# Attention in a hybrid trunk: the coming step's scores placed behind a head's first turned block

## The chip, the cores and the metric

The kernel runs on one core of one Trainium2 chip. The metric is the time of one execution on the device in microseconds (us). The median of three runs is 1386.56 us (1386.48 to 1388.01). A profile is one execution taken by the hardware profiler; its times count from the first instruction of the span.

The engines are named as the profile names them: PE is TensorE, DVE is VectorE, ACT is ScalarE, POOL is GpSimd, SP is SyncE, which issues DMAs. Each engine runs its own instructions in the order in which the program writes them, and waits at semaphores that other engines raise.

## The reference

One layer: RMSNorm, attention and a pooling mixer side by side, merged by gates, a projection, then an MLP. All of the change lies in the attention. For every tile of 128 queries and each of 2 groups of 4 heads it takes three softmaxes over scores with a linear distance penalty, and adds three products with values:

```python
s_c = einsum(qs, k_cmp) - slopes * dist_c     # 63 compressed keys
s_s = einsum(qs, k_g)   - slopes * dist_s     # selected blocks: all blocks up to the query here
s_w = einsum(qs, k_w)   - slopes * dist_w     # window of 512 + 128 keys
o = g[0] * softmax(s_c) @ v_cmp + g[1] * softmax(s_s) @ v_g + g[2] * softmax(s_w) @ v_w
```

With 1024 tokens there are 16 blocks of 64, and the top 16 are selected, so the second branch is plain causal attention.

## The kernel before

The program is written out by hand, engine by engine (`nc.tensor`, `nc.vector`, `nc.scalar` and so on); no scheduler moves anything. The order of the work is the order of the loops in each engine's function.

**Numbers in two parts.** A float32 factor is kept as a high part (fp32r, what PE multiplies) and a low part (the number less its high part). ACT writes high parts with a copy, DVE writes low parts with a subtraction, and a product is the sum of high and low products.

**Steps, heads, blocks.** The attention has NIT = 16 steps, counted 0 to 15: for each of the two groups the query tiles in the order 7, 1, 6, 2, 5, 3, 4, 0. Step 0 is tile 7, step 1 tile 1, step 8 tile 7 of the second group. A step has four heads, r = 0 to 3, called head one to four here. Tile i has i+1 key blocks of the selected branch, up to 5 of the window and one compressed block; `chunk` (L409) deals the blocks of a step out to its four head slots. Large tiles (even steps) have 11 to 14 blocks, 2 to 4 in a slot; small tiles (odd steps) have 3 to 9, none to 3 in a slot.

**A pipeline over two steps.** While the blocks of a step are multiplied with values, the scores and softmax weights of the next, the coming, step are made, one head in each head slot:

- PE `scores` (L2517) writes the coming tile's scores of one head to psU: the selected branch to psS0, window and compressed to psS1. Each has one buffer, so it waits until DVE has read the head before (`m_slc`, `m_win`).
- DVE `maxima` (L1821) reads both, adds the distance penalty, writes rows to SBUF (prob) and takes row maxima; its last instruction is nb (L1860).
- ACT `exponentials` (L1205), three for a head (selected, window, compressed), need nb.
- DVE `weights` (L1862) needs the exponentials' sums: a reciprocal (L1869), the gate, and three scalings (L1872, L1874). A head's weights are done in the next head slot; in the last slot those of head three and of head four.
- PE `turn` (L2543): four transposes (L2550) bring one block's rows of four heads into psX[0] or psX[1] in turn. It waits until DVE has done the low part of the block two before it (`pt_lo`), and at a step's first block for all weights of the step (`p_ready`).
- ACT `prob_hi` (L1217, L1221) and DVE `prob_lo` (L1878, L1886) write that block's high part (pth) and low part (ptl).
- PE `high_product` (L2557, L2565) and `low_product` (L2568, L2571) add it to psX[2], one and two blocks later. The compressed block is the last of a step: its low part lies in the other half of pth, and its one product (L2578, `last_products`) waits for that low part.

**The gates' projection fills PE.** Between these, PE does a projection in 16 parts per step (`gates`, L2580): three matmuls of 512 columns each (L2280 to L2282) into psX[3]. Four parts fall to each head slot. The first eight are one half of the tokens, the next eight the other; after each half ACT reads the bank (`gate_hi`, L1230, L1235), and the other half's first part, in head three, waits for that (`z_ready`).

**The second head's extra.** In head two ACT also writes the high part of the query tile two steps on (`query_hi`, L1124) as soon as its DMA has landed, ahead of the head's first block, and DVE its low part (`query_lo`, L1667) behind the maxima.

**Order in a head slot, before.** PE: scores of the coming tile, then the blocks; behind the first of them stand the low and high products of the blocks before. DVE: maxima, then first low part, weights of the head before, and the other low parts. Only in head one of even steps the first low part stands inside the maxima. ACT: high part and exponential in turn, one by one; in head one of even steps two high parts come first. When head four has four blocks (steps 0 and 8), DVE does the coming step's last weights ahead of the fourth low part (`own`, L1920).

Of the kernel before, what the change touches and what calls it, by code (L numbers as in the profile page):

```python
# [16 lines left out]
def hybrid_trunk(nc, x, norm1_g, w_in, cmp_pe, cmp_w1, cmp_w2, w_attn_proj, w_pool, pool_scale,  # L17
# [75 lines left out]
    with ctx:  # L93
# [58 lines left out]
        NIT = len(ITER)  # L152
# [889 lines left out]
        def _(act):  # L1042
# [204 lines left out]
            for it in range(NIT):  # L1247
                for r in range(GR):
                    if r == 0 and 1 <= it <= Z_STEPS:
                        gate_hi(it, 1)  # L1250
                        if GATE_LEAD[it]:
                            out_half(it - 1)
                    if r == 0 and it < Z_STEPS:
                        split_hi(NZ + it + 2, (NZ + it) % 2, raw_need(NZ + it + 2))
                    if r == 2 and it < Z_STEPS:
                        gate_hi(it + 1, 0)
                    if r == 1 and it + 2 < NIT:
                        query_hi(it + 2)

                    todo = chunk(it, r)  # L1260
                    early = 1 if r == 0 and it % 2 == 0 and len(todo) > 1 else 0
                    if early:
                        prob_hi(todo[0][0], todo[0][1])
                    for k in range(max(len(todo) - early, 3)):
                        if k + early < len(todo):
                            prob_hi(todo[k + early][0], todo[k + early][1])
                        if k < 3 and it + 1 < NIT:
                            exponentials(it + 1, r, k)
                    if it == NIT - 1 and r == 0:
                        split_hi(N3, N3 % 2, raw_need(N3))  # L1270
                    if it == NIT - 1 and r == 1:
                        act.wait_ge(s_win, GR * NIT)
                        part_hi(yhi[:, 0:2, 0:HALF], yraw[:, 0:2, 0:HALF])
                    if it == NIT - 1 and r == GR - 1:
                        part_hi(yhi[:, 2:4, 0:HALF], yraw[:, 2:4, 0:HALF])
                if it == Z_STEPS:
                    gate_hi(it + 1, 0)
                if it + 1 == NIT or not GATE_LEAD[it + 1]:
                    out_half(it)
# [246 lines left out]
        def _(dve):  # L1526
# [378 lines left out]
            for it in range(NIT):  # L1905
                for r in range(GR):
# [4 lines left out]
                    if early:  # L1911
                        maxima_selected(it + 1, r)
                        prob_lo(todo[0][0], todo[0][1])
                        maxima_local(it + 1, r)
                    elif it + 1 < NIT:
                        maxima(it + 1, r)
                    if r == 1 and it + 2 < NIT:
                        query_lo(it + 2)
# [358 lines left out]
        def _(pe):  # L2277
# [325 lines left out]
            for it in range(NIT):  # L2603
                recent = []
                for r in range(GR):
                    if it + 1 < NIT:
                        scores(it + 1, r)
                    if r == 0 and it and GATE_LEAD[it]:
                        last_products(it - 1)
                    todo = chunk(it, r)  # L2610
                    q, g0, g1 = gate_share(it, r)
                    if it == r == 0:
                        lead = 3
# [9 lines left out]
                    for k, (B, kind, kb) in enumerate(todo):  # L2623
                        turn(it, B, kind, kb)
                        if len(recent) > 1:
                            low_product(it, *recent[-2])
                        gates(q, share[2 * k], share[2 * k + 1])
                        if recent:
                            high_product(it, *recent[-1])
                        recent.append((B, kind, kb))  # L2630
                        gates(q, share[2 * k + 1], share[2 * k + 2])
                if it + 1 == NIT or not GATE_LEAD[it + 1]:
                    last_products(it)
# [296 lines left out]
```

## Time and profile before

| | |
|---|---|
| median of 3 runs | 1386.56 us |
| the profiled execution | 1386.47 us |
| its span | 1384.7 us |
| PE busy | 1374.4 us, 99% of the span |
| DVE busy | 1039.8 us, 75% |
| ACT busy | 740.9 us, 54% |
| POOL busy | 207.9 us, 15% |
| mean granted clock of TensorE | 0.999 |

Matmuls are pipelined and their ends in the profile are modelled: a matmul of 512 columns is drawn with 0.39 us while the next one starts about 0.23 us after it. So the starts tell PE's pace, and its busy share does not tell how much it waits. Of DVE and ACT too the next row often starts up to 0.1 us before the drawn end of the row ahead. In the timeline a row is: start in us, duration in us, engine, line, operation, what it writes and reads, shapes; brackets give idle time before it and who ended it.

### The profile page before, as it was taken

What the parts mean: (1) busy time and instruction counts of PE and PEld (TensorE: products, weight loads), DVE (VectorE), ACT (ScalarE), POOL (GpSimd) and SP (SyncE); (2) the same over time, 40 slices, a digit from 0 to 9 for tenths busy, and PEclk for the clock granted to TensorE, in tenths of its full rate; (3) what the DMA queues carried; (4) which work ended last, traced back from release to release, by engine and by line L of the source; (5) the groups of instructions that cost most, each with busy time, mean ns of one, the idle gap of its engine ahead of it and who ended that gap; (6) DMA issues with size and microseconds to landing.
All of it is one profiled execution on the core that took longest, in us unless ns stands there. A gap on an engine that the chain in (4) does not pass through costs nothing.

```text
span 1384.7 us, 19115 instructions
## 1 busy us (share of the span) xinstructions
PE 1374.4 (99%) x6581; PEld 1138.0 (82%) x6581; DVE 1039.8 (75%) x2050; ACT 740.9 (54%) x1436; POOL 207.9 (15%) x203
## 2 busy tenths in 40 slices
PE   9999999999999999999999999999999999999998
PEld 7788778888888888788888888888888888888887
DVE  6977487888788888856568877778695968777664
ACT  6433446676666666622235655545464646555454
POOL 5133100101010100000230030212213040302100
PEclk9999999999999999999999999999999999999999
DMA  6446531222222121754222184654639192836553
GB/s 223 124 151 182 159 92 51 65 62 65 62 66 61 45 63 54 236 182 151 76 94 89 47 149 94 126 111 86 135 83 162 50 167 58 153 91 132 96 168 122
DMA packets 162141, 151.75 MB, mean 110 GB/s; under 512 B 12691, under 2 KB 125127, under 8 KB 162048
## 3 DMA queue, kind: packets, MB, share of 16 engines
q1 hardware_dynamic: 145920, 121.20, 28.8%
q0 software_dynamic: 16128, 29.37, 14.5%
q8 instruction: 51, 0.84, 0.2%
q14 instruction: 42, 0.34, 0.1%
HBM read 94.43 MB, written 56.10 MB: 109 GB/s over the span
## 4 chain that ended last, share of the span: by engine, by line
PE 96%; DVE 2%; ACT 1%; issue 1%; DMA 0%; SPq 0%; POOL 0%; ACTq 0%; DVEq 0%; POOLq 0%
PE psU L2280 5%; PE psU L2281 5%; PE psU L2282 5%; PE psX L2550 4%; PE psU L2733 4%; PE psU L2735 4%; PE psU L2734 4%; PE psX L2280 4%; PE psX L2281 4%; PE psX L2282 4%; PE psU L2770 4%; PE psU L2772 4%; PE psU L2771 4%; PE psX L2733 3%; PE psX L2735 3%; PE psX L2734 3%
## 5 line engine op out<-in xcount | busy, mean ns | idle before, releaser
L1038 POOL DMA_DIRECT2D residual_scratch<-csum x112 | 98.3, 914 | 482.4 <-DVE csum L2165 410.3
L1988 DVE TENSOR_TENSOR ring_lo<-raw,ring_hi 128x512 fp32r<-128x512 f32 x150 | 103.2, 688 | 65.5 <-ACT ring_hi L1333 65.5
L1221 ACT ACTIVATE pth<-psX 128x512 fp32r<-128x512 f32 x148 | 88.1, 595 | 73.1 <-PE psX L2550 72.6
L1333 ACT ACTIVATE ring_hi<-raw 128x512 fp32r<-128x512 f32 x150 | 92.6, 624 | 64.0 <-PE psU L2772 23.3
L1886 DVE TENSOR_TENSOR ptl<-psX,pth 128x512 fp32r<-128x512 f32 x132 | 90.6, 689 | 28.8 <-ACT pth L1221 27.7
L1213 ACT ACTIVATE prob<-prob,nb 128x640 f32<-128x640 f32 (+7 forms) x128 | 93.5, 731 | 26.9 <-DVE nb L1860 26.7
L2280 PE MATMUL psX<-ahi,whi 128*128 128x512 f32 x256 | 103.2, 403 | 0.0
L2281 PE MATMUL psX<-alo,whi 128*128 128x512 f32 x256 | 100.9, 394 | 0.0
L2282 PE MATMUL psX<-ahi,wlo 128*128 128x512 f32 x256 | 100.5, 392 | 0.0
L2550 PE MATMUL psX<-ident,prob 128*128 128x128 f32 x592 | 89.5, 274 | 0.8 <-DVE prob L1874 0.5
L1010 POOL TENSOR_TENSOR wlo<-wraw,whi 128x1024 fp32r<-128x1024 f32 x14 | 33.6, 2402 | 330.6 <-DVE prob L1874 330.6
L2550 PEld LDWEIGHTS psX<-ident,prob 128*128 128x128 f32 x592 | 69.3, 140 | 15.7 <-DVE ptl L1886 2.6
L2280 PE MATMUL psU<-ahi,whi 128*128 128x512 f32 x184 | 72.0, 392 | 0.0
L2282 PE MATMUL psU<-ahi,wlo 128*128 128x512 f32 x184 | 71.6, 389 | 0.0
L2281 PE MATMUL psU<-alo,whi 128*128 128x512 f32 x184 | 71.6, 389 | 0.0
L1408 ACT ACTIVATE csum<-psU 128x512 f32<-128x512 f32 x84 | 49.2, 596 | 39.1 <-PE psU L2772 31.4
L1414 ACT ACTIVATE csum<-csum 128x512 f32<-128x512 f32 x64 | 40.4, 631 | 49.9 <-DVE csum L2122 49.9
L1841 DVE CUSTOM_DVE_ANT_0 prob<-psU,T 128x1024 f32<-128x1024 f32 (+7 forms) x64 | 48.1, 752 | 22.9 <-PE psU L2529 22.7
L1988 DVE TENSOR_TENSOR ring_lo<-t,ring_hi 128x512 fp32r<-128x512 f32 x60 | 41.2, 687 | 31.4 <-ACT ring_hi L1333 31.4
L1872 DVE TENSOR_SCALAR prob<-prob,rs 128x640 f32<-128x640 f32 (+7 forms) x128 | 57.6, 493 | 2.3
L2282 PEld LDWEIGHTS psX<-ahi,wlo 128*128 128x128 f32 x256 | 48.1, 188 | 11.2
L1333 ACT ACTIVATE ring_hi<-t 128x512 fp32r<-128x512 f32 x60 | 37.7, 629 | 35.6 <-DVE t L2001 21.4
(374 smaller groups left out, 4043.5 us busy)
## 6 DMA issues: line engine op xcount, KB each, us to landing
raw<-in_w_ff_dram SPq DMA_DIRECT2D x120, 256.0 KB, 4.4
residual_scratch<-csum POOLq DMA_DIRECT2D x112, 256.0 KB, 5.9
wraw<-in_w_in_dram SPq DMA_DIRECT2D x21, 512.0 KB, 4.1
gate_scratch<-zst SPq DMA_DIRECT2D x32, 256.0 KB, 3.1
mg<-gate_scratch SPq DMA_DIRECT2D x16, 512.0 KB, 3.4
proj_scratch<-stage SPq DMA_DIRECT2D x30, 256.0 KB, 2.0
duo_w<-in_w_in_dram SPq DMA_DIRECT2D x20, 256.0 KB, 4.9
xt<-in_x_dram SPq DMA_DIRECT2D x8, 512.0 KB, 6.9
```

What stands on the lines that cost most here:

```text
L1038: pool.dma_start(resid[rows, cols], sums[b][e][:], accum_op=ALU.add).then_inc(added[b][e], 16)
L1213: nc.scalar.activation(cols, cols, ACT.Exp, scale=2.0 ** -(g * GR + r + 1), bias=nb[:, it % 2, r, b:b + 1], accum_out=esum[:, it % 2, r, b ...
L1333: nc.scalar.activation(weights_of(g)[0], raw_of(g), ACT.Copy).then_inc(w_hi, 1)
L1886: nc.vector.tensor_tensor(dst[part, B % 2], psX[part, B % 2], pth[part, B % 2].bitcast(f32), ALU.subtract).then_inc(pt_lo, 1)
L1988: nc.vector.tensor_tensor(lo, raw_of(g), hi.bitcast(f32), ALU.subtract).then_inc(w_lo, 1)
L2280: nc.tensor.matmul(ps, whi[:, slot, w], hi[:, k, cols], start=start, stop=False)
L2281: nc.tensor.matmul(ps, whi[:, slot, w], lo[:, k, cols], start=False, stop=False)
L2282: return nc.tensor.matmul(ps, wlo[:, slot, w], hi[:, k, cols], start=False, stop=stop)
L2550: last = nc.tensor.transpose(psX[:, B % 2, r * P:(r + 1) * P], PB[it % 2][:, r, col:col + P], ident[:])
L2733: nc.tensor.matmul(ps, hi[:, k], a, start=first and k == 0, stop=False, skip_group_check=more)
L2734: nc.tensor.matmul(ps, hi[:, k], b, start=False, stop=False, skip_group_check=more)
L2735: last = nc.tensor.matmul(ps, lo[:, k], a, start=False, stop=k == HK - 1, skip_group_check=more)
```

## The change

It applies to heads two to four (r = 1 to 3) when the head has more than one block and the step is not the last. On PE the scores of the coming tile go from the front of the head slot to behind its first turned block and the low and high product that follow. On DVE the first block's low part goes ahead of the maxima. On ACT the first two high parts go ahead of the first exponential, as in head one of even steps. 36 of the 64 head slots change.

```diff
@@ ACT
-                    early = 1 if r == 0 and it % 2 == 0 and len(todo) > 1 else 0
+                    early = 1 if (r or it % 2 == 0) and len(todo) > 1 else 0
                     if early:
                         prob_hi(todo[0][0], todo[0][1])
                     for k in range(max(len(todo) - early, 3)):
@@ DVE
                     elif it + 1 < NIT:
+                        if r and len(todo) > 1:
+                            early = 1
+                            prob_lo(todo[0][0], todo[0][1])
                         maxima(it + 1, r)
@@ PE
-                    if it + 1 < NIT:
+                    todo = chunk(it, r)
+                    late = r and len(todo) > 1 and it + 1 < NIT
+                    if it + 1 < NIT and not late:
                         scores(it + 1, r)
                     if r == 0 and it and GATE_LEAD[it]:
                         last_products(it - 1)
-                    todo = chunk(it, r)
...
                         recent.append((B, kind, kb))
+                        if late and k == 0:
+                            scores(it + 1, r)
                         gates(q, share[2 * k + 1], share[2 * k + 2])
```

On DVE, step 2, head two: L1886 is a block's low part, L1860 the end of the maxima, L1669 the query's low part, L1869 to L1874 the weights of head one. Before:

```order
L1860 TENSOR_SCALAR nb<-mx 128x3
L1669 TENSOR_TENSOR ql<-qraw,qh 128x512
L1886 TENSOR_TENSOR ptl<-psX,pth 128x512
L1869 RECIPROCAL rs<-esum 128x3
L1870 TENSOR_TENSOR rs<-gates,rs 128x3
L1872 TENSOR_SCALAR prob_78<-prob_78,rs 128x384 x2
L1874 TENSOR_SCALAR prob_78<-kC,rs 128x128
L1886 TENSOR_TENSOR ptl<-psX,pth 128x512 x2
```

After, from the last low parts of head one (two of the three in the first row) to those of head two (the last row holds two of head two and the first of head three):

```order
L1886 TENSOR_TENSOR ptl<-psX,pth 128x512 x3
L1841 ISA prob_78,mx<-psU,T_71 128x384
L1841 ISA mx 128x1
L1852 ISA prob_78,mx<-psU,TW 128x384
L1852 ISA mx 128x1
L1856 ISA kC,mx<-psU,TC 128x64
L1856 ISA mx 128x1
L1860 TENSOR_SCALAR nb<-mx 128x3
L1669 TENSOR_TENSOR ql<-qraw,qh 128x512
L1869 RECIPROCAL rs<-esum 128x3
L1870 TENSOR_TENSOR rs<-gates,rs 128x3
L1872 TENSOR_SCALAR prob_78<-prob_78,rs 128x384 x2
```

The head's first low part moved from between the query's low part and the weights to ahead of the whole maxima.

On ACT, step 0, head four, of four blocks: L1221 is a block's high part, L1213 an exponential (the one of kC is the compressed branch), L1228 belongs to the end of the step. Before:

```order
L1221 ACTIVATE pth<-psX 128x512
L1213 ACTIVATE prob_78,esum<-prob_78,nb 128x256
L1221 ACTIVATE pth<-psX 128x512
L1213 ACTIVATE prob_78,esum<-prob_78,nb 128x256
L1221 ACTIVATE pth<-psX 128x512
L1213 ACTIVATE kC,esum<-kC,nb 128x64
L1221 ACTIVATE pth<-psX 128x512
L1228 ACTIVATE otmp<-psX 64x512
```

After:

```order
L1221 ACTIVATE pth<-psX 128x512 x2
L1213 ACTIVATE prob_78,esum<-prob_78,nb 128x256
L1221 ACTIVATE pth<-psX 128x512
L1213 ACTIVATE prob_78,esum<-prob_78,nb 128x256
L1221 ACTIVATE pth<-psX 128x512
L1213 ACTIVATE kC,esum<-kC,nb 128x64
L1228 ACTIVATE otmp<-psX 64x512
```

The last exponential stood ahead of the last high part and now stands behind it.

On PE, step 1, head three (the lines of the new program are three higher): L2528 to L2541 are scores, L2550 a transpose, L2571 a low and L2565 a high product, L2280 to L2282 a part of the gates. Before, with what each waits for:

```order
L2540 MATMUL psU<-kW,qh 128x192
L2541 MATMUL psU<-kW,ql 128x192
L2550 MATMUL psX<-ident,prob_78 128x128 [waits pt_lo]
L2550 MATMUL psX<-ident,prob_78 128x128 x3
L2571 MATMUL psX<-ptl,vS 128x512 [waits pt_lo]
L2280 MATMUL psX<-ahi,whi 128x512 [waits z_ready]
L2281 MATMUL psX<-alo,whi 128x512
L2282 MATMUL psX<-ahi,wlo 128x512
L2565 MATMUL psX<-pth,vS 128x512 [waits pt_hi]
```

After:

```order
L2553 MATMUL psX<-ident,prob_78 128x128 [waits pt_lo]
L2553 MATMUL psX<-ident,prob_78 128x128 x3
L2574 MATMUL psX<-ptl,vS 128x512 [waits pt_lo]
L2283 MATMUL psX<-ahi,whi 128x512 [waits z_ready]
L2284 MATMUL psX<-alo,whi 128x512
L2285 MATMUL psX<-ahi,wlo 128x512
L2568 MATMUL psX<-pth,vS 128x512 [waits pt_hi]
L2531 MATMUL psU<-kS,qh 128x512 [waits m_slc]
L2532 MATMUL psU<-kS,ql 128x512
```

The eight score matmuls, which stood ahead of the transposes, now stand behind the high product; with them gone from the front, the waits for `pt_lo` and `z_ready` come earlier in the slot.

## Rows read from the trace of the kernel before

**Rows 1.** Page, part 4: the chain that ended last, shares by engine

```profile
PE 96%; DVE 2%; ACT 1%; issue 1%; DMA 0%; SPq 0%; POOL 0%; ACTq 0%; DVEq 0%; POOLq 0%
```

**Rows 2.** Windows view, attention stretch: us, each engine's busy us, granted clock, DMA

```profile
188.00:568.00 380.00, 378.53 (x2064) 317.22 (x2063) 310.57 (x949) 254.41 (x611) 33.63 (x14) 1.00 0.22 65
```

**Rows 3.** Timeline of TensorE, step 1, third head: start us, us, engine, line, op

```profile
241.37 0.39 PE L2528 MATMUL psU<-kS,qh 128*128 128x512 f32 x1
...
242.84 0.60 PE L2550 MATMUL psX<-ident,prob 128*128 128x128 f32 x4
...
243.51 0.39 PE L2280 MATMUL psX<-ahi,whi 128*128 128x512 f32 x1
```

**Rows 4.** Timeline of ScalarE, second heads of steps 2, 4 and 10

```profile
260.88 0.63 ACT L1128 ACTIVATE qh<-qraw 128x512 fp32r<-128x512 f32 x1 [0.79 <-DMA qraw<-proj_scratch]
261.42 0.58 ACT L1221 ACTIVATE pth<-psX 128x512 fp32r<-128x512 f32 x1
...
309.92 0.58 ACT L1221 ACTIVATE pth<-psX 128x512 fp32r<-128x512 f32 x1
...
450.89 0.58 ACT L1221 ACTIVATE pth<-psX 128x512 fp32r<-128x512 f32 x1
```

**Rows 5.** Timeline of VectorE, step 10, second head

```profile
450.18 0.55 DVE L1841 CUSTOM_DVE_ANT_0 prob<-psU,T 128x384 f32<-128x384 f32 x1
...
451.47 0.68 DVE L1669 TENSOR_TENSOR ql<-qraw,qh 128x512 fp32r<-128x512 f32 x1
452.07 0.68 DVE L1886 TENSOR_TENSOR ptl<-psX,pth 128x512 fp32r<-128x512 f32 x1
452.67 0.17 DVE L1869 RECIPROCAL rs<-esum 128x3 f32<-128x3 f32 x1
...
453.93 1.28 DVE L1886 TENSOR_TENSOR ptl<-psX,pth 128x512 fp32r<-128x512 f32 x2
```

**Rows 6.** Timeline of TensorE, first score matmul of head three, steps 2, 4, 10

```profile
265.25 0.34 PE L2528 MATMUL psU<-kS,qh 128*128 128x384 f32 x1
...
314.35 0.40 PE L2528 MATMUL psU<-kS,qh 128*128 128x512 f32 x1
...
455.24 0.34 PE L2528 MATMUL psU<-kS,qh 128*128 128x384 f32 x1
```

**Rows 7.** Timeline of VectorE, step 4, second head

```profile
309.10 0.68 DVE L1841 CUSTOM_DVE_ANT_0 prob<-psU,T 128x512 f32<-128x512 f32 x1
...
310.66 0.69 DVE L1669 TENSOR_TENSOR ql<-qraw,qh 128x512 fp32r<-128x512 f32 x1
...
311.86 0.17 DVE L1869 RECIPROCAL rs<-esum 128x3 f32<-128x3 f32 x1
...
313.25 1.28 DVE L1886 TENSOR_TENSOR ptl<-psX,pth 128x512 fp32r<-128x512 f32 x2
```

**Rows 8.** Timeline of ScalarE, end of step 0

```profile
228.72 0.34 ACT L1213 ACTIVATE kC<-kC,nb 128x64 f32<-128x64 f32 x1
228.96 0.19 ACT L1213 ACTIVATION_READ_ACCUMULATOR kC<-kC,nb 128x1 f32 x1
229.83 0.60 ACT L1221 ACTIVATE pth<-psX 128x512 fp32r<-128x512 f32 x1 [0.69 <-PE psX L2550]
```

**Rows 9.** Timeline of VectorE, end of step 0

```profile
229.46 0.17 DVE L1869 RECIPROCAL rs<-esum 128x3 f32<-128x3 f32 x1
...
230.70 0.69 DVE L1886 TENSOR_TENSOR pth<-psX,pth 64x512 fp32r<-64x512 f32 x1
```

**Rows 10.** Timeline of TensorE, last product of step 0

```profile
231.45 0.50 PE L2578 MATMUL psX<-pth,vC 128*128 128x512 f32 x1 [0.26 <-DVE pth L1886]
```

**Rows 11.** Timeline of ScalarE, step 1, second head into third

```profile
241.87 0.57 ACT L1235 ACTIVATE zst<-psX 128x512 f32<-128x512 f32 x1
```

**Rows 12.** Timeline of ScalarE, an exponential of step 13's last head

```profile
540.75 0.82 ACT L1213 ACTIVATE prob<-prob,nb 128x640 f32<-128x640 f32 x1
```

**Rows 13.** Timeline of TensorE, first transposes of step 14

```profile
543.70 0.66 PE L2550 MATMUL psX<-ident,prob 128*128 128x128 f32 x4
```

## The prediction

> **What bounds the kernel now.** I read the page's chain first: TensorE (PE) holds 96% of the work that ended last [rows 1]. Then the windows view over the attention stretch, where the whole edit lies: from 188 to 568 us PE is busy for 378.53 of 380 us at a granted clock of 1.00 [rows 2]. Since the ends of matmuls are modelled, a short wait can hide inside a busy row, so I went on by starts in the timeline: four transposes and a low product take 0.67 us from start to start (242.84 to 243.51) [rows 3]. Such distances repeat, and the places where one is longer are few. So PE sets the pace, each step's PE work is the same before and after, and the edit can act only through waits: those it takes from PE and those it gives. The last view was the timeline of VectorE (DVE) and ScalarE (ACT), since both run their rows in the written order, and a row that waits holds all behind it.
>
> **What the change does, part by part.** It adds and removes no instruction. Of 64 head slots, 36 move: heads two to four wherever the head has at least two blocks. Nothing changes on SyncE or GpSimd, and no DMA is issued elsewhere, though the splits on GpSimd that wait for a head's weights start as much later as those.
>
> On PE the scores step behind the head's first turned block, the low and high products that belong there and, with two blocks in the head, one gate product. The matmuls are the same ones, so in themselves they cost nothing. What can cost is the wait of the first turned block: it needs the low part of the block two before it, and until now the scores lay ahead of it and gave that low part time.
>
> On DVE the first low part goes ahead of the head's maxima. It waits for the high part on ACT; while DVE waits there, maxima, weights and every later low part of the head stand behind it. On ACT the first two high parts go ahead of the head's first exponential, and the last exponential now stands behind the last high part of a four-block head.
>
> *Term 1, second head into third, steps 0, 2, 4, 10, 12.* In the second head of a step ACT does the high part of a new query tile first, so the first high part is late. In step 10 it starts at 450.89 and takes 0.58, so it ends at 451.47 [rows 4]. Before, DVE had done the maxima by then (from 450.18). Now everything comes after: low part 0.60 (452.07 to 452.67), maxima 1.29 (450.18 to 451.47), the query's low part 0.60 (451.47 to 452.07), weights 1.26 (452.67 to 453.93), second low part 0.68 [rows 5]. That is 4.43 us, so the second low part ends at 455.90. Head three used to begin with its scores at 455.24 [rows 6]; it now begins there with a block that needs this low part: a wait of 0.7 us. In step 2 the query comes late from its DMA (260.88), the first high part ends at 262.00 [rows 4], the second low part at 266.43, and PE is ready at 265.25 [rows 6]: 1.2 us. In step 4 the high part ends at 310.50 [rows 4]; maxima take 1.56 and weights 1.39 there [rows 7], the other rows as above, in all 4.83: 315.33 against 314.35 [rows 6], 1.0 us. Step 12 repeats step 4: 1.0. Step 0, with the shortest rows, I put at 0.2; steps 6, 8 and 14 have slack. Sum 4.1 us.
>
> *Term 2, the ends of steps 0 and 8.* Their last head has four blocks, and DVE does the weights of the coming step ahead of the last low part. Those weights wait for the last exponential. It ran at 228.72, ahead of the last high part [rows 8], and the weights went at 229.46 [rows 9]. Now it comes behind that high part, 229.83 to 230.43. Exponential with its read-out 0.43 (228.72 to 229.15): 230.86. Weights 1.24, low part 0.69 [rows 9]: 232.8. The step's last product, which waits for it, went at 231.45 [rows 10]: 1.3 us later, and nothing on PE can be done meanwhile. Twice: 2.6.
>
> *Term 3, the third head of steps 1 and 9.* Scores took 241.37 to 242.84 there [rows 3]. With them gone from the front, the first gate product of the head's half follows after 0.67 us, at 242.04. It needs its PSUM bank read out by ACT, which goes on from 241.87 for 0.57, to 242.44 [rows 11]: 0.4 us, twice 0.8.
>
> *Term 4, the ends of steps 5 and 13.* The last head has two blocks, and now all three exponentials stand behind the second high part, where one stood ahead. That makes the head's weights later by one exponential, 0.82 us [rows 12]. In step 13 the next step's first block starts as soon as these weights are there, at 543.70 [rows 13]: 0.8. Step 5 has some slack, I take 0.4. Sum 1.2.
>
> *Term 5.* Step 14, where little gate work is left to cover anything: 0.3.
>
> *Together* 4.1 + 2.6 + 0.8 + 1.2 + 0.3 = 9.0 us. No row shows these waits themselves, so each is bounded: from below at or under zero where another queue was the later one anyway (terms 1, 3 and 4 could fall to a third, and a wait of the third block on the first low part could go, 0.1 to 0.3 us in a step), from above by PE standing in every moved head for the 0.7 us of step 10. I take the values worked out, as each lies beside the rows of its own place. Sum by the lower ends: +3. The profiled execution took 1386.47 us (span 1384.70 and 1.77 around it), 0.09 under the median of the runs shown: 1386.5 + 9.0 = **1395.5 us**.
>
> **A rule weighed.** The row says: the granted clock is 1.00, the upper of its two levels (2.4 GHz), over the whole stretch, although PE stood for 1.5 us in it [rows 2]. The Trainium skill, "TensorE: Matmul & The Clock Gate", section "HAM oscillation — how this bites in real kernels", says that a PE which idles while it waits can be gated down to half rate, so that the work behind the wait runs cold. By that rule the new waits would cost more than themselves; the last rival prices it. So far the trace speaks for the sum without it.
>
> **Rivals.**
> - *The slack absorbs it; no change.* If DVE and ACT make up in the next head what they lose, or the terms are half of what I think and old waits go in turn, the time is 1386 to 1389. For it: PE has short waits now and in most moved heads the low part that the turned block needs ends over 1 us ahead. Against it: terms 2 and 3 are fixed by the order of rows and have no slack to draw on.
> - *Not slower, but faster: low parts first free the turned blocks' buffer.* Place: the third block of each moved head, which waits for the first block's low part; that low part no longer stands behind maxima. It decides if the first high part is early, so that DVE need not wait for it, and if the weights still end before the step does. Price: no more than the time in which PE stands today. By the records that is 380 - 378.53 = 1.5 us [rows 2], with what modelled ends hide perhaps 3: 1383.5 us. Against it: the high part is late in five second heads [rows 4].
> - *PE stands in every moved head.* If DVE, whose every row in a head now hangs on the first high part, never catches up, each of the 36 moved heads pays what step 10 pays: 36 x 0.7 = 25 us, 1411.5. Against it: in heads three and four ACT has no query to do first.
> - *The clock falls behind the new waits.* The transposes and the low product behind each of some nine waits then run at 1.2 instead of 2.4 GHz, 0.67 us more each [rows 3]: 6 us on top, 1401.5. Against it: the clock of [rows 2]. This is the rule above made into a price.
>
> **How the numbers follow.** The forecast, with its own range of 1390 to 1402, has a chance of 0.73. No change has 0.11, faster 0.05, every moved head 0.08, the clock 0.03. What a measurement of this kernel can tell from no change is about 0.2%, 2.8 us. Slower by more than that is the sum of the forecast, the moved heads and the clock: 0.84; within it 0.11; faster 0.05. The range that should hold eight in ten leaves out the faster case and most of the two others' ends: 1389.5 to 1403.
>
> **What would show it.** In the profile after, the attention stretch is about 9 us longer and everything after it as long as now. PE's idle time there rises from 1.5 us to several, put down to low parts at the transposes and at the last product. Term 1 is right if in step 2 the first low part of head two comes ahead of the maxima, DVE idle before it, and PE waits at head three's first transposes; term 2, if the last product of step 0 waits over 1 us on a low part that follows weights; term 3, if the gate product in head three of step 1 waits for the read-out of its bank; term 4, if the first transposes of step 14 wait 0.8 us longer for weights. The forecast is wrong if the stretch is not longer, or if the waits lie in heads three and four themselves.

## The result and the profile after

The changed kernel takes 1399.16 us (median of 4 runs, 1398.63 to 1399.65) beside 1386.52 us for the kernel before on the same chip (4 runs, 1386.44 to 1388.01): a ratio of 1.0091, 95% interval 1.0079 to 1.0103. It is 12.6 us slower; the forecast was 9.0 us slower, with a range that reached to 1403. The profiled span is 1397.2 us against 1384.7, 12.5 longer, and by the starts on TensorE (PE) all of it, 12.46 us, lies between the first head of step 0 and the end of step 15.

The page's chain by engine, of the kernel after, answers to [rows 1]:

```profile
PE 90%; DVE 4%; ACT 3%; issue 1%; DMA 0%; SPq 0%; POOL 0%; ACTq 0%; DVEq 0%; POOLq 0%
```

PE still holds most of it, but VectorE (DVE) and ScalarE (ACT) have gone from 3% together to 7%. The windows view of the same stretch of work, now 12.5 us longer, answers to [rows 2]; columns as there:

```profile
188.00:580.50 392.50, 383.00 (x2064) 315.63 (x2063) 308.31 (x949) 250.50 (x611) 33.53 (x14) 1.00 0.21 62
```

As many matmuls, and PE idle for 392.50 - 383.00 = 9.5 us where it was 1.5. That is 8.0 us more, while the stretch grew by 12.5: the other 4.5 us lie inside rows that count as busy, since the ends of matmuls are modelled. The granted clock stayed at 1.00, the upper level, through all these waits. What PE waits for there (us in total, times, the longest), of the kernel after:

```profile
PE psX L2581 <- DVE pth L1886: 3.4, 3, 1.6
PE psX L2553 <- DVE ptl L1886: 2.9, 4, 1.0
PE psX L2283 <- ACT zst L1235: 2.2, 4, 1.2
PE psX L2553 <- DVE prob L1874: 0.5, 1, 0.5
```

PE's lines moved by 3: L2553 are the transposes, L2581 the last product of a step, L2283 a gate product, L2531 a score. By the timeline the first group is the ends of steps 0 and 8 (term 2) and a short wait at the end of step 14; the second the third heads of steps 2, 4, 10 and 12 (term 1). The third holds two kinds: the third heads of steps 1 and 9 (term 3, 1.21 and 0.29), and the first heads of steps 6 and 14 (0.33 each), where the prediction had no such wait. DVE's own waits in the same stretch show what the order did to it:

```profile
DVE ptl L1886 <- ACT pth L1221: 57.0, 68, 2.2
DVE prob L1841 <- PE psU L2532: 9.1, 10, 1.5
```

Before, these two read 27.7 us in 47 waits and 22.7 in 31. DVE waits less for scores and twice as long for ACT's high parts, with the maxima, the weights and the later low parts queued behind that wait.

Since idle time tells only part, I measured by starts: from the first PE row of a head slot to that of the next, after less before, summed by the terms of the prediction (all numbers us):

| place | forecast | measured |
|---|---|---|
| T1: head two into three, steps 0, 2, 4, 10, 12 | 4.1 | 0.31 + 0.84 + 0.92 + 0.73 + 0.92 = 3.7 |
| T2: ends of steps 0 and 8 | 2.6 | 1.33 + 1.35 = 2.7 |
| T3: third heads of steps 1 and 9 | 0.8 | 1.51 + 0.57 = 2.1 |
| T4: first heads of steps 6 and 14 | 1.2 | 0.58 + 1.01 = 1.6 |
| T5: later heads of step 14 | 0.3 | 0.2 |
| first heads of steps 4 and 12 | none | 0.32 + 0.32 = 0.6 |
| all other slots | none | 1.5, none above 0.21 |
| sum | 9.0 | 12.5 |

Term 1 in step 2, DVE in the second head (the rows that answer to [rows 5] and [rows 7]):

```profile
264.62 0.69 DVE L1886 TENSOR_TENSOR ptl<-psX,pth 128x512 fp32r<-128x512 f32 x1 [1.72 <-ACT pth L1221]
265.23 0.55 DVE L1841 CUSTOM_DVE_ANT_0 prob<-psU,T 128x384 f32<-128x384 f32 x1
...
266.52 0.68 DVE L1669 TENSOR_TENSOR ql<-qraw,qh 128x512 fp32r<-128x512 f32 x1
267.12 0.17 DVE L1869 RECIPROCAL rs<-esum 128x3 f32<-128x3 f32 x1
...
268.38 1.28 DVE L1886 TENSOR_TENSOR ptl<-psX,pth 128x512 fp32r<-128x512 f32 x2
```

and PE at the first transposes of head three, where [rows 6] has a score:

```profile
269.12 0.66 PE L2553 MATMUL psX<-ident,prob 128*128 128x128 f32 x4 [1.02 <-DVE ptl L1886]
```

DVE stands 1.72 us for the first high part, then does everything of the prediction's list one after the other; the second low part is the first of the last row's two, and PE goes at 269.12, while the other of the two still runs. The forecast for this wait was 1.2, it is 1.02. Part of the difference is the query's DMA: ACT waited 0.36 us for it in this profile, 0.79 in that of the kernel before [rows 4].

Term 2, the end of step 0: ACT, DVE and PE, which answer to [rows 8], [rows 9] and [rows 10].

```profile
230.04 0.60 ACT L1221 ACTIVATE pth<-psX 128x512 fp32r<-128x512 f32 x1 [0.52 <-PE psX L2553]
230.53 0.34 ACT L1213 ACTIVATE kC<-kC,nb 128x64 f32<-128x64 f32 x1
```

```profile
230.99 0.18 DVE L1869 RECIPROCAL rs<-esum 128x3 f32<-128x3 f32 x1 [1.24 <-ACT kC L1213]
...
232.25 0.69 DVE L1886 TENSOR_TENSOR pth<-psX,pth 64x512 fp32r<-64x512 f32 x1
```

```profile
233.00 0.50 PE L2581 MATMUL psX<-pth,vC 128*128 128x512 f32 x1 [1.60 <-DVE pth L1886]
```

The last exponential now follows the fourth high part, the weights follow the exponential, the fourth low part the weights, and PE stands 1.60 us where it stood 0.26.

Term 3, step 1: PE in head three (answers to [rows 3]) and ACT (answers to [rows 11]).

```profile
242.88 0.60 PE L2553 MATMUL psX<-ident,prob 128*128 128x128 f32 x4
243.24 0.48 PE L2574 MATMUL psX<-ptl,vS 128*128 128x512 f32 x1
244.93 0.50 PE L2283 MATMUL psX<-ahi,whi 128*128 128x512 f32 x1 [1.21 <-ACT zst L1235]
```

```profile
241.12 0.63 ACT L1128 ACTIVATE qh<-qraw 128x512 fp32r<-128x512 f32 x1 [1.86 <-DMA qraw<-proj_scratch]
...
244.30 0.58 ACT L1235 ACTIVATE zst<-psX 128x512 f32<-128x512 f32 x1
```

The gate product waits for its bank as forecast, but for longer, because ACT itself is late: it waited 1.86 us for the query's DMA, where in the profile before it waited 0.53.

Term 4, the start of step 14 (answers to [rows 13]): PE and ACT after, and PE before, from the first score of the coming step:

```profile
552.93 0.22 PE L2531 MATMUL psU<-kS,qh 128*128 128x128 f32 x1
...
554.45 0.47 PE L2283 MATMUL psX<-ahi,whi 128*128 128x512 f32 x1 [0.33 <-ACT zst L1235]
...
555.53 0.66 PE L2553 MATMUL psX<-ident,prob 128*128 128x128 f32 x4
```

```profile
553.39 0.34 ACT L1213 ACTIVATE kC<-kC,nb 128x64 f32<-128x64 f32 x1
...
553.73 0.58 ACT L1235 ACTIVATE zst<-psX 128x512 f32<-128x512 f32 x1
```

```profile
541.91 0.22 PE L2528 MATMUL psU<-kS,qh 128*128 128x128 f32 x1
...
542.85 0.48 PE L2280 MATMUL psX<-ahi,whi 128*128 128x512 f32 x1
```

The first transposes come 11.83 us later than before, the scores ahead of them 11.02 later: 0.8 us, the price of one exponential [rows 12]. Yet PE loses most of it earlier. The gate product ahead of the transposes comes 11.60 later, so 0.58 us are lost there, since the read-out of its bank stands behind the head's last exponential on ACT. The weights, late by the same exponential, add the other 0.24 at the transposes, and the head's remaining 0.2 is at the next turned block. In step 6 the gate product is the whole loss, and the transposes wait for nothing:

```profile
359.15 0.47 PE L2283 MATMUL psX<-ahi,whi 128*128 128x512 f32 x1 [0.33 <-ACT zst L1235]
```

### The profile page after: what moved, and what is told of

The parts are those of the page before. It is cut to its first block, busy times and chain, and to the rows that moved or that the text cites. A ratio compares the mean times of both kernels' runs of the same rounds, so it can differ in the third digit from the quotient of the medians.

```text
span 1397.2 us, 19115 instructions
## 1 busy us (share of the span) xinstructions
PE 1378.0 (99%) x6581; PEld 1135.3 (81%) x6581; DVE 1036.8 (74%) x2050; ACT 736.5 (53%) x1436; POOL 207.5 (15%) x203
## 4 chain that ended last, share of the span: by engine, by line
PE 90%; DVE 4%; ACT 3%; issue 1%; DMA 0%; SPq 0%; POOL 0%; ACTq 0%; DVEq 0%; POOLq 0%
PE psU L2283 5%; PE psU L2285 5%; PE psU L2284 5%; PE psU L2739 4%; PE psU L2741 4%; PE psU L2740 4%; PE psX L2553 4%; PE psU L2776 4%; PE psU L2778 4%; PE psU L2777 4%; PE psX L2283 3%; PE psX L2739 3%; PE psX L2741 3%; PE psX L2740 3%; PE psX L2284 3%; PE psX L2285 3%
## 5 line engine op out<-in xcount | busy, mean ns | idle before, releaser
L1221 ACT ACTIVATE pth<-psX 128x512 fp32r<-128x512 f32 x148 | 87.8, 593 | 96.4 <-PE psX L2553 96.0
L1886 DVE TENSOR_TENSOR ptl<-psX,pth 128x512 fp32r<-128x512 f32 x132 | 90.0, 688 | 57.3 <-ACT pth L1221 57.0
L1213 ACT ACTIVATE prob<-prob,nb 128x640 f32<-128x640 f32 (+7 forms) x128 | 93.2, 730 | 28.4 <-DVE nb L1860 28.4
L2283 PE MATMUL psX<-ahi,whi 128*128 128x512 f32 x256 | 104.9, 410 | 2.2 <-ACT zst L1235 2.2
L2553 PE MATMUL psX<-ident,prob 128*128 128x128 f32 x592 | 89.7, 274 | 3.8 <-DVE ptl L1886 2.9
L2553 PEld LDWEIGHTS psX<-ident,prob 128*128 128x128 f32 x592 | 71.0, 140 | 25.9 <-DVE ptl L1886 9.4
L2283 PE MATMUL psU<-ahi,whi 128*128 128x512 f32 x184 | 72.0, 392 | 0.0
L2283 PEld LDWEIGHTS psX<-ahi,whi 128*128 128x128 f32 x256 | 48.5, 190 | 9.9 <-ACT zst L1235 2.5
```

What stands on the lines that cost most here:

```text
L1213: nc.scalar.activation(cols, cols, ACT.Exp, scale=2.0 ** -(g * GR + r + 1), bias=nb[:, it % 2, r, b:b + 1], accum_out=esum[:, it % 2, r, b ...
L1886: nc.vector.tensor_tensor(dst[part, B % 2], psX[part, B % 2], pth[part, B % 2].bitcast(f32), ALU.subtract).then_inc(pt_lo, 1)
L2283: nc.tensor.matmul(ps, whi[:, slot, w], hi[:, k, cols], start=start, stop=False)
L2553: last = nc.tensor.transpose(psX[:, B % 2, r * P:(r + 1) * P], PB[it % 2][:, r, col:col + P], ident[:])
```

## The experiments

Each kernel is the changed one with the edit shown, unless it says otherwise; `early` on ACT is the line of the diff ahead. Times are medians, each with its ratio to the kernel before, measured beside it. "By place" is measured as in the table above, with the same sums, on one profile of each kernel.

**The parts alone.** First only the scores move on PE, then only DVE and ACT:

```diff
@@ pe_alone, ACT
-                    early = 1 if (r or it % 2 == 0) and len(todo) > 1 else 0
+                    early = 1 if r == 0 and it % 2 == 0 and len(todo) > 1 else 0
@@ pe_alone, DVE
-                        if r and len(todo) > 1:
+                        if False:
@@ dve_act_alone, PE
-                    late = r and len(todo) > 1 and it + 1 < NIT
+                    late = False
```

> Only the scores move on TensorE; VectorE and ScalarE keep the order of before. My theory: the loss from the second head into the third (3.7 us in the profile after) and the 2.7 us at the ends of steps 0 and 8 go, since maxima no longer stand behind the first low part and the last exponential is again ahead of the last high part. What stays is the bank that ScalarE has to read out before the gate product of head three in steps 1 and 9 (0.8 to 2.1 us) and later weights at the ends of odd steps (about 2 us). Sum 3 to 5 us over before: 1389.5 to 1391.5. Rival, the moved scores alone carry the loss, because the turned blocks lose the time that the scores gave them: 1397 to 1399. Rival, the order on VectorE and ScalarE alone carries it: 1386 to 1387.

> Only the orders on VectorE and ScalarE change; the scores stay in front of the head's blocks. My theory: the ends of steps 0 and 8 keep their 2.7 us, the ends of steps 5 and 13 theirs (about 1.5 to 2.5), nothing in head three of steps 1 and 9; from head two into three the scores again cover most of the wait, so 0.5 us in place of 3.7. Sum about 5 to 6 us over before: 1391.5 to 1392.5. Rival, the moved scores alone carry the loss: 1386 to 1387. Rival, the order on VectorE and ScalarE alone carries it: 1397 to 1399.

PE alone: 1394.47 us, 1.0055 [1.0042, 1.0069]; DVE and ACT alone: 1398.25, 1.008 [1.0066, 1.0094]. Both expectations missed: each part is dear by itself. By place, PE alone has term 3 (1.18), nothing of term 2, 0.6 of term 1, and loses 4.6 us at the first heads of even steps. DVE and ACT alone have all of term 2 (2.7) and nothing in the slots of terms 1 and 3; they lose 4.7 us at those first heads and another 4.7 in third and fourth heads. PE's waits in the stretch, first of PE alone, then of DVE and ACT alone:

```profile
PE psX L2581 <- DVE pth L1886: 2.1, 5, 0.8
PE psX L2283 <- ACT zst L1235: 1.1, 3, 0.4
PE psX L2553 <- DVE prob L1874: 0.9, 2, 0.5
```

```profile
PE psX L2581 <- DVE pth L1886: 5.6, 9, 1.6
PE psX L2553 <- DVE prob L1874: 0.8, 2, 0.5
PE psX L2553 <- DVE ptl L1886: 0.7, 3, 0.3
PE psX L2283 <- ACT zst L1235: 0.7, 3, 0.2
```

The last products of more steps wait than in the whole change (5 and 9 times against 3). DVE's waits fit one pattern: if scores come late and DVE does the maxima first, the low parts queue behind the wait for scores (49.0 us of it with PE alone, 22.7 before); if low parts go first and the scores stay early, the maxima and weights queue behind the high part (64.8 us with DVE and ACT alone, 27.7 before). Added up, the parts cost 7.6 + 11.6 = 19.2 us by place, together 12.5. So term 2 belongs to ACT's and DVE's order, term 3 to PE's, and term 1 needs both, but for 0.44 us in step 2: there, with DVE and ACT alone, head three's first transposes wait for the same low part behind the scores.

**Which heads.** Change kept for heads three and four only; kept in even steps only; ACT's old order in head four; old order in steps 1 and 9:

```diff
@@ not_head_two: r > 1 in place of r on ACT, DVE and PE, here PE
+                    late = r > 1 and len(todo) > 1 and it + 1 < NIT
@@ even_steps, ACT and DVE alike, here PE
+                    late = r and it % 2 == 0 and len(todo) > 1 and it + 1 < NIT
@@ act_head_four_old, ACT
+                    early = 1 if (0 < r < GR - 1 or r == 0 and it % 2 == 0) and len(todo) > 1 else 0
@@ not_step_one, ACT and DVE alike, here PE
+                    late = r and ITER[it][1] != 1 and len(todo) > 1 and it + 1 < NIT
```

> The change in heads three and four alone, head two as before on all three engines. My theory: of the 12.6 us the 3.7 us that are lost from the second head into the third in steps 0, 2, 4, 10 and 12 go, the rest stays: 1395.4. Rival, VectorE is simply behind after the reordering and pays at the next place where it is waited for: 1398 to 1399.

> The change in even steps alone. My theory: what odd steps do goes, that is the bank read-out in head three of steps 1 and 9 (2.1 us in the profile after) and the late weights at the start of steps 4, 6, 12 and 14 (2.2 us): 1394.8. Rival, the late weights of the even steps come from the even steps' own maxima: 1397.

> The whole change, but in head four ScalarE keeps the order of before, high part and exponential in turn. My theory: the last exponential of steps 0 and 8 is again ahead of the last high part, so their 2.7 us go; the ends of steps 5 and 13 stay as they are, since there the exponentials start late because of the maxima in either order. 1396.5. Rival, the last low part of these steps is late because VectorE does maxima and weights later, not because of the exponential: 1399, no gain.

> The changed kernel, with the order of before in steps 1 and 9 alone. Theory (the loss of 1.5 and 0.6 us at the third head of these steps is the gate product that waits for its bank, once the scores no longer lie ahead of it): all 2.1 us go, 1397.1 us. Rival (in step 1 the late query DMA, which holds ScalarE 1.9 us in head two, costs by itself behind a late end of step 0, about 1 us, so that only 1.1 go): 1398.0 us. The timeline of step 1 tells which: in the rival ScalarE still waits over 1.5 us for the query's DMA and the third head still starts about 1 us later than 12 heads before.

| kernel | us | ratio | T1 | T2 | T3 | T4 | all by place |
|---|---|---|---|---|---|---|---|
| the change | 1399.16 | 1.0091 [1.0079, 1.0103] | 3.7 | 2.7 | 2.1 | 1.6 | 12.5 |
| not_head_two | 1393.27 | 1.0045 [1.0031, 1.0059] | -0.4 | 2.6 | 1.7 | 1.4 | 6.5 |
| even_steps | 1394.32 | 1.0057 [1.0043, 1.007] | 3.8 | 2.6 | 0.3 | 0.2 | 8.4 |
| act_head_four_old | 1396.93 | 1.0072 [1.0058, 1.0086] | 4.1 | 0.0 | 1.1 | 1.8 | 10.3 |
| not_step_one | 1397.00 | 1.0077 [1.0063, 1.0091] | 3.6 | 2.7 | 0.0 | 1.6 | 10.3 |

Each edit takes away the terms it aims at: term 1 goes with head two, term 2 with ACT's order in head four, term 3 with steps 1 and 9, terms 3 (but for 0.3) and 4 with the odd steps. Two took more along. Without head two the total fell by 2 us more than the theory had it, as small losses behind it went too. With ACT's old order in head four term 3 halved, for in that profile ACT waited only 0.33 us for step 1's query (more on this below).

Term 4 did not go with ACT's old order in head four (1.8), so the cause I gave, three exponentials behind two high parts in head four of steps 5 and 13, isn't needed for it. The old order doesn't bring the exponentials back, because the first of them now waits for maxima that come late themselves, here in step 13:

```profile
549.00 0.84 ACT L1213 ACTIVATE prob<-prob,nb 128x640 f32<-128x640 f32 x1 [3.16 <-DVE nb L1860]
```

PE alone, without any change on ACT, and DVE and ACT alone, without any on PE, each lose 2.4 us there, more than half of it in waits of the last product ahead. So either half of the change makes the end of these odd steps late.

The end of step 0 with ACT's old order, PE's last product:

```profile
231.86 0.50 PE L2581 MATMUL psX<-pth,vC 128*128 128x512 f32 x1 [0.28 <-DVE pth L1886]
```

0.28 us, where the change waits 1.60 and the kernel before 0.26 [rows 10].

**The query's part in head two.** Its high part goes behind the first block's high part on ACT, its low part behind the head's low parts on DVE; in all steps, then in even steps only:

```diff
@@ ACT
-                    if r == 1 and it + 2 < NIT:
-                        query_hi(it + 2)
...
                     for k in range(max(len(todo) - early, 3)):
+                        if k == 0 and r == 1 and it + 2 < NIT:
+                            query_hi(it + 2)
@@ DVE, behind the maxima
-                    if r == 1 and it + 2 < NIT:
-                        query_lo(it + 2)
@@ DVE, behind the low parts
+                    if r == 1 and it + 2 < NIT:
+                        query_lo(it + 2)
```

> The whole change, but in head two the high part of the new query tile goes behind the first block's high part on ScalarE, and its low part behind all low parts of the head on VectorE. My theory: the wait from head two into three comes from VectorE standing for a first high part that the query holds back, and from the query's low part ahead of the second one. Of the 3.7 us at that place about 1 is left: 1396.4. Rival, VectorE's own work in the head (maxima and weights ahead of the second low part) sets it: 1399, no change.

> The changed kernel, but in the second head of even steps alone the query's high part goes behind the first high part on ScalarE and its low part behind all low parts on VectorE; odd steps keep the order of the change. Theory (the loss from head two into head three of even steps, 3.7 us, is the late first high part, and what the kernel with the query behind in all steps lost again came from its odd steps): the 3.7 us go and nothing comes in their place: 1399.2 - 3.7 = about 1395.4 us, and the third heads of steps 5 and 13 and the starts of steps 4 and 12 stand as in the changed kernel. Rival (a query that comes later costs wherever it is moved, so that the loss only changes its place): 1398 to 1399 us.

In all steps: 1398.34 us, 1.0084 [1.007, 1.0097]. Term 1 is gone (-0.1 by place), yet the total hardly moved, and the 1396.4 us expected was missed: 0.79 us came at the third heads of steps 5 and 13 each, and 0.8 more at the starts of steps 4 and 12 each. In even steps only: 1394.84, 1.0064 [1.005, 1.0078], 4.3 us below the change: term 1 is gone and little takes its place (0.4 us, in the third heads of steps 2 and 10); 0.9 us of the gain is step 1, where the query was in time. So the query's part in head two makes term 1, and what the first of the two lost lies in odd steps. The edit moves the query's high and low part together, so how much of term 1 belongs to each isn't shown. The timeline shows how the odd steps lose. DVE in step 5, head two, with the query behind in all steps:

```profile
343.79 0.68 DVE L1885 TENSOR_TENSOR ptl<-psX,pth 128x512 fp32r<-128x512 f32 x1
344.39 2.56 DVE L1668 TENSOR_TENSOR ql<-qraw,qh 128x512 fp32r<-128x512 f32 x1
346.87 0.68 DVE L1885 TENSOR_TENSOR ptl<-psX,pth 128x512 fp32r<-128x512 f32 x1
```

GpSimd (POOL) at the same time, and PE at the block that waits in the end:

```profile
344.00 2.39 POOL L1010 TENSOR_TENSOR wlo<-wraw,whi 128x1024 fp32r<-128x1024 f32 x1 [23.34 <-DVE prob L1873]
```

```profile
351.56 0.66 PE L2552 MATMUL psX<-ident,prob 128*128 128x128 f32 x4 [0.59 <-DVE ptl L1885]
```

The query's low part, 0.68 us long in each of its 14 rows of the kernel before, takes 2.56: until POOL's split is over (346.39) and 0.56 us more. POOL's split starts when the head's weights are done, so a query behind the weights falls into it: 11 of the 14 rows are longer than 1.4 us. The next low parts queue behind it.

**What is not to blame, and a cure for all.** The third head alone in even steps; the kernel before with the fourth low part ahead of the last weights in steps 0 and 8; the change in even steps with all cures; the order of before with the two edits that seemed to have shortened a slot:

```diff
@@ even_head_three: r == 2 and it % 2 == 0 in place of r, on ACT, DVE and PE
@@ before_low_first: the kernel before, DVE
-                    own = min(len(todo), 3) if r == GR - 1 else None
+                    own = len(todo) if r == GR - 1 else None
@@ all_cures: even_steps, query_behind_even, ACT of act_head_four_old, and own as above
@@ step_two_low_first: r == 2 and it == 2 in place of r, and own as above
```

> The change only in head three of even steps, 8 of the 36 heads. My theory: none of the four kinds of place is left, so the move costs nearly nothing: 0.3 to 0.8 us over before, 1387.0. Rival, every moved head costs its share of the 12.6 us, 0.35: 1389.3.

> The kernel before, with one thing other: in head four with four blocks (steps 0 and 8) VectorE does the fourth low part ahead of the coming step's last weights. My theory: the last product there waits 0.4 us for that low part, which stands behind 1.2 us of weights; the weights have over 1 us to spare before the next step's first block. 0.8 us less: 1385.7. Rival, the weights become the later one: 1386.5 or more.

> The order of the change in even steps only, with a cure for each place: the query behind the first high part in head two, the old order of ScalarE in head four, and the fourth low part ahead of the last weights at the ends of steps 0 and 8. Theory (the loss is the sum of named places, each with its own row that comes late): of the 8.4 us that the change in even steps cost by place, head two into three (3.8), the ends of steps 0 and 8 (2.6) and step 1 behind them (0.3) go, and the fourth low part gives back some 0.5; left are the starts of steps and the third head of step 6: 1386.3 + 1.1 = about 1387 us, no change that can be measured. Rival one (each moved head costs something, wherever it lies): 1389 us and more. Rival two (the order frees the turned blocks' buffer earlier and gains once its waits are gone): 1384 us or less.

> The order of before, but for the third head of step 2 alone, which has that of the change, and with the fourth low part ahead of the last weights at the ends of steps 0 and 8. Of all heads moved in the runs so far, only step 2's second slot became shorter (0.37 us by place, with the third head's scores behind its first turned block while head two stays as before), and the fourth low part gave 0.25 us twice. Theory (the new order gains where the first turned block's low part is long there, and only there): 0.9 us less by place, 1385.5 us, at the edge of what five rounds can tell. Rival (the shorter slot only borrows from the next one): 0.5 us less, 1385.9 us, which the slots of step 2 would tell, not the time.

| kernel | us | ratio | by place |
|---|---|---|---|
| even_head_three | 1386.87 | 1.0003 [0.9994, 1.0012] | -0.1 |
| before_low_first | 1385.70 | 0.9997 [0.9988, 1.0006] | -0.6 |
| all_cures | 1388.26 | 1.0014 [1.0005, 1.0023] | 1.8 |
| step_two_low_first | 1385.83 | 0.9995 [0.9986, 1.0004] | -0.9 |

Eight moved third heads cost nothing that the time shows, so it is not each moved head that pays. By place they cost 0.3 us at a gate product in step 6, against 0.37 less in step 2. That gain isn't the order's: it lies in step 2's second head, which this kernel doesn't move. ACT waits there 0.37 us for the query's DMA, where in the profile of the kernel before it waited 0.79 [rows 4], and the short wait of PE on a low part behind it (0.15 us) is gone:

```profile
260.36 0.63 ACT L1128 ACTIVATE qh<-qraw 128x512 fp32r<-128x512 f32 x1 [0.37 <-DMA qraw<-proj_scratch]
```

With all cures, of 12.6 us some 1.9 are left, a little above the 1 us of the theory and under the rival's 3. PE waits in that kernel's stretch:

```profile
PE psX L2558 <- DVE prob L1877: 0.5, 1, 0.5
PE psX L2654 <- ACT zst L1235: 0.3, 1, 0.3
PE psX L2586 <- DVE pth L1889: 0.2, 1, 0.2
```

These are no more than the kernel before has; the 1.8 us by place are spread in pieces of 0.1 to 0.3, the largest in the third heads of steps 2 and 6 and the fourth of step 14, less 0.3 in step 2's second head, where the query came without a wait. The last kernel's slots are shorter by twice 0.25 at the ends of steps 0 and 8, which before_low_first shows too, and by 0.37 in step 2. The second was credited to step 2's moved third head, but it lies in the second head again, and here the timeline shows no wait for the query at all. So neither its theory nor its rival holds: the third head's order gains nothing there. In time even the sum is below what the runs can tell. No version was found that is measurably faster than the kernel before.

The late query of step 1 was settled on the way. With all cures ACT waits for it as long as in the changed kernel:

```profile
234.24 2.92 SPq L662 DMA_DIRECT2D qraw<-proj_scratch  x2
```

```profile
239.49 0.63 ACT L1128 ACTIVATE qh<-qraw 128x512 fp32r<-128x512 f32 x1 [1.73 <-DMA qraw<-proj_scratch]
```

and in step 1 loses 0.00 by place, because there the scores still lie ahead of the turned block. In not_step_one the wait is 0.87 and the loss 0.00; only with a wait of 2.19 (even_steps) does an unmoved step 1 lose 0.3. Where the scores were moved, the loss at step 1's third head follows the wait:

| | query_behind_even | act_head_four_old | pe_alone | not_head_two | the change | query_behind |
|---|---|---|---|---|---|---|
| ACT's wait for the query, us | none shown | 0.33 | 1.01 | 1.55 | 1.86 | 2.18 |
| lost at the third head, us | 0.57 | 0.57 | 0.58 | 1.13 | 1.51 | 1.84 |

So some 0.57 us of it is the order, as in step 9, and what lies above is the query's lateness past 1 us. The rival of not_step_one, that the late query costs by itself, is out for waits up to 1.7 us.

## Why the prediction was right, and where its sizes were off

*What bounds.* Right: PE sets the pace, the same matmuls run at the same clock, and everything lost is waits of PE in the attention.

*Term 1.* Right in mechanism and size, 3.7 for 4.1. Steps 0, 2, 4, 10 and 12 are the ones that pay, DVE idles ahead of the first low part, and with head two as before, or with its query moved in even steps, the term goes. Step 2's share hangs on the query's DMA as well: with the same head order it was 0.71, 0.84, 0.94 and 1.18 us where ACT waited 0.23 (not_step_one), 0.36 (the change), 0.47 (even_steps) and 0.70 (act_head_four_old).

*Term 2.* Right to 0.1 us, and shown by ACT's old order in head four, which takes it to 0.0.

*Term 3.* The step of the sum that was mis-sized most: 0.8 against 2.1. In step 9 it is 0.57 for 0.4. In step 1 I took ACT's read-out from before to stay where it was; in the profile the query's DMA came later, the scores that had covered such a delay were gone, and it became 1.51, of which 0.57 is the order. I named scores as cover for the bank's read-out only, and did not ask how much lateness of ACT they had covered elsewhere in the same head. Step 6's third head, of two blocks too, paid 0.2 at such a gate product, and I had not counted it.

*Term 4.* 1.6 for 1.2, in part by luck. In step 14 the weights and the first transposes came 0.8 us later, as worked out, but PE had already stood for 0.58 of it at a gate product whose bank ACT reads out behind the same exponentials. The prediction has no such wait there, and in step 6 it is the whole 0.58, where I had put 0.4 on weights. Nor is ACT's order in head four what it takes: with the old order the loss stays.

*Term 5.* 0.2 for 0.3.

*Not foreseen.* The first heads of steps 4 and 12, 0.6 us: of each 0.32, some 0.13 lies at a gate product behind the read-out of its bank, and most of the rest at the second head's first transposes, which follow a low part that scores had covered. Then 1.5 us in small pieces. With term 3 these make most of the 3.5 us that the forecast was short.

*The rivals.* That slack absorbs it fell: terms 2 and 3 are there at full price. The faster case, low parts that free their buffer earlier, shows nowhere: the one slot that came out shorter, 0.37 us in step 2, goes with an earlier query. Every moved head paying 0.7 us fell with the eight third heads that cost nothing. The clock did not fall: 1.00 over a stretch with 9.5 us of waits. By the rule of the Trainium skill weighed in the prediction ("TensorE: Matmul & The Clock Gate", section "HAM oscillation — how this bites in real kernels") such waits could have run the work behind them cold. Here none did; the longest was 1.6 us, and longer ones were not tried.

*In the experiments* my expectations for the parts alone were wrong. I had worked out each part's new waits in the order of the whole change, and a part alone makes a different order, in which other rows queue.

## What to carry to other kernels

When three engines run written orders in step, price a moved row by what queues behind the new wait on every engine, to the end of the head: here a high part that came late reached PE through the maxima and weights between two low parts. Work that is moved off the front of a slot was cover for all that is late there, a DMA included, so list everything that it covered, and look at the places where the slot ahead is already late. A slot that differs between two profiles need not be the edit's doing: look first at what its engines waited for, DMAs above all. Undoing a part of such a change does not give that part's price, since the parts make one order; undo it by place.

## What the runs showed of the hardware

- A DVE subtraction with both inputs in SBUF (query's low part, 128x512) took 1.45 to 2.57 us in place of 0.68 when POOL's 2.4 us split, SBUF to SBUF, had started first: it ended some 0.55 us behind POOL's end (query_behind, 11 rows). In the other 3 rows DVE had started 0.2 us ahead; there it took 0.68, and POOL's split 2.7. Low parts with one input in PSUM were not held: in query_behind_even two of them, from 265.66, took 1.28 together as everywhere, with POOL's split running from 265.88 to 268.27. The Trainium skill, "SBUF — State Buffer", section "SBUF: two separate sides", says that the ports which DVE and GpSimd share are an exclusive lock, that a DVE operation with two SBUF inputs contends for it with a GpSimd operation that reads SBUF, and that whichever starts first keeps it for its whole length while the other is blocked. The trace agrees.
- SyncE's issue of step 1's two query loads took 1.32 us in the kernel before, 2.94 in the changed one, 2.92 with all cures and 1.30 in query_behind_even, so it follows neither the order nor the end of step 0 (that end is late in the second and the fourth of these). Over the fourteen profiles it runs from 1.30 to 3.08. Each kernel has one profile, so how far it changes from run to run of one kernel isn't known; what makes it slow stays open.
- Waits of up to 1.6 us on PE, 9.5 us of 392.5 in all, left the granted clock at 1.00.
